# Router on the normalized rows, first tile chosen early, and the last layer's base formed in the last expert

## The diff under test

The router's products run on the turned z with the scale multiplied into its weights (wrs), and the shift comes in through one product of ones with scaled rows (wr_bias). The choice is cut in steps for each tile, tile 0's placed ahead of tile 1's normalization, and the first gather runs tile by tile. The turned pick matrices are made inside expert 0. In the last expert VectorE gates y_t and adds the residual, and that expert's result is gated before its scatter. The flag is loaded ahead of the last pair, the usual end stands inside a branch, and SyncE stores the output in four pieces.

```diff
+            for t in range(NT):
+                for half in range(2):
+                    hs = slice(half * W, (half + 1) * W)
+                    sp.wait_ge(z_ready, 3 * NT + 2 * t + half + 1)
+                    sp.dma_start(out[0, t * P:(t + 1) * P, hs], x_t[:, t, hs]).then_inc(out_stored, 16)
+            sp.wait_ge(out_stored, 16 * 2 * NT)
...
+            def z_columns(t):
+                for half in range(2):
+                    act.wait_ge(zturn_full, 2 * t + half + 1)
+                    act.activation(big_a[:, 4 * half:4 * half + 4, t * P:(t + 1) * P],
+                                   Y_B[2 * t + half][:].rearrange("p (k s) -> p k s", k=4),
+                                   ACT.Copy).then_inc(zturn_read, 1)
...
+            z_columns(0)
             splits.ahead(("rwo", 1))
             deviation(2, 1)
-            modulate_folded(2, 1, split=False)
-            for t in range(NT):
-                act.wait_ge(gap_ready, t + 1)
-                act.activation(rt[:, t, 5, 2:3], rt[:, t, 5, 0:1], ACT.Exp).then_inc(gap_exp, 1)
+            weight_gap(0)
+            z_columns(1)
             take_gate_row()
+            weight_gap(1)
...
+                def turned_put(n):
+                    act.wait_ge(putturn_full, n + 1)
+                    act.activation(put_all[:, SEQ + n * W:SEQ + (n + 1) * W], SMALL_B[:],
+                                   ACT.Copy).then_inc(putturn_read, 1)
                 splits.start_pass(p)
                 if p == 0:
-                    act.wait_ge(logits_full, 1)
+                    act.wait_ge(logits_full, NT)
...
-                        act.wait_ge(me["down_done"], pr * (2 * EHALVES) + (r + 1) * EHALVES)
+                        gated = p or (final and r == 1)
+                        if not gated:
+                            act.wait_ge(me["down_done"], pr * (2 * EHALVES) + (r + 1) * EHALVES)
...
+                            hs = slice(half * W, (half + 1) * W)
+                            if gated:
+                                act.wait_ge(me["ye_gated"], pr * 4 + (2 * r + half + 1) if p else half + 1)
+                            act.activation(ye_hi[:, hs], ye_t[:, hs] if gated else Y_B[half][:],
                                            ACT.Copy).then_inc(me["ye_ready"], 1)
...
+            overflow = experts(0)
+            with act.If(overflow < 1):
+                sqrt_table()
+                for t in range(NT):
+                    deviation(3, t)
...
+                whi, wlo = chunks(m, 2, D)
+                hs = slice(half * W, (half + 1) * W)
+                for k in range(2):
+                    ins = three_passes(banks[half][:], hf_hi[:, k0 + k, :], hf_lo[:, k0 + k, :],
+                                       whi[:, k, hs], wlo[:, k, hs], start=False, stop=(k == 1))
                 return ins
...
+            def turn_z(t):
+                pe.wait_ge(z_ready, NT * 2 + t + 1)
+                for half in range(2):
+                    turn_four(Y_B[2 * t + half], lambda j: x_t[:, t, (4 * half + j) * P:(4 * half + j + 1) * P])\
+                        .then_inc(zturn_full, 1)
+            def logits(t):
+                dst = LOGITS_B[t][:, 0:NE]
+                pe.matmul(dst, ones[:], wr_bias, start=True, stop=False)
+                for k in range(KD):
+                    if k % 4 == 0:
+                        pe.wait_ge(zturn_read, 2 * t + k // 4 + 1)
+                    ins = pe.matmul(dst, big_a[:, k, t * P:(t + 1) * P], wrs[:, k, :], start=False, stop=(k == KD - 1))
+                ins.then_inc(logits_full, 1)
+            turn_z(0)
             half_product(Y_B[3], ("rwo", 1), 1, 1).then_inc(y_full, 1)
-            pe.wait_ge(wr_loaded, 16)
-            for t in range(NT):
-                if t:
-                    turn_x(3, [t])
-                pe.wait_ge(pair_free, PAIR_AT["mod3"] + 2 * (t + 1))
-                for k in range(KD):
-                    ins = pe.matmul(TURN_B[:, t * NE:(t + 1) * NE], big_a[:, k, t * P:(t + 1) * P], wr[:, k, :],
-                                    start=(k == 0), stop=(k == KD - 1))
-            ins.then_inc(logits_full, 1)
+            pe.wait_ge(wr_scaled, 1)
+            logits(0)
             gate_row_product(3)
+            turn_z(1)
+            mask = [rt[:, t, 6, :] for t in range(NT)]
             pe.wait_ge(masks_ready, 1)
-            mask = [rt[:, t, 6, :] for t in range(NT)]
-            pe.matmul(SMALL_B[:, 0:NE], before[:], mask[0], start=True, stop=True)
-            pe.matmul(SMALL_B[:, NE:2 * NE], before[:], mask[1], start=True, stop=False)
-            pe.matmul(SMALL_B[:, NE:2 * NE], ones[:], mask[0], start=False, stop=True)
-            pe.matmul(SMALL_B[:, 2 * NE:3 * NE], ones[:], mask[0], start=True, stop=False)
-            pe.matmul(SMALL_B[:, 2 * NE:3 * NE], ones[:], mask[1], start=False, stop=True).then_inc(places_full, 1)
+            pe.matmul(places[0], before[:], mask[0], start=True, stop=True).then_inc(places_full, 1)
+            logits(1)
+            pe.matmul(places[1], ones[:], mask[0], start=True, stop=False)
...
-                pe.wait_ge(me["picks_ready"], 1)
-                gather(0, 0)
-                pe.wait_ge(me["ue_ready"], 1)
-                gather(0, 1)
-                pe.wait_ge(me["picks_ready"], 2)
-                for j in range(4):
-                    turn_four(claim(), lambda i: pick[:, (4 * j + i) * P:(4 * j + i + 1) * P]).then_inc(pair_full, 1)
...
+                def first_gather(t, half):
+                    for j in range(4):
+                        k = 4 * half + j
+                        ins = pe.matmul((SMALL_B, Y_B[0])[half][:, j * P:(j + 1) * P], x_t[:, t, k * P:(k + 1) * P],
+                                        pick[:, t * P:(t + 1) * P], start=False, stop=(t == NT - 1 and j == 3))
+                    return ins
+                if p == 0:
+                    zeros = future[:, 0:1].to_broadcast([P, W])
+                    for bank in (SMALL_B, Y_B[0]):
+                        pe.matmul(bank[:], ident_b[:], zeros, start=True, stop=False)
+                    pe.wait_ge(me["picks_ready"], 1)
+                    for half in range(2):
+                        first_gather(0, half)
+                    pe.wait_ge(masks_ready, 2)
+                    pe.matmul(places[1], before[:], mask[1], start=False, stop=True).then_inc(places_full, 1)
+                    pe.matmul(totals, ones[:], mask[0], start=True, stop=False)
+                    pe.matmul(totals, ones[:], mask[1], start=False, stop=True).then_inc(totals_full, 1)
+                    pe.wait_ge(me["picks_ready"], 2)
+                    for half in range(2):
+                        first_gather(1, half).then_inc(me["pick_full"], 1)
+                    pe.wait_ge(pair_free, PAIR_AT["turn_put2"])
...
                                 pe.wait_ge(me["ye_split"], pr * 4 + (2 * r + 1))
                             for j in range(2):
                                 m = part_of(("down", s, j))
+                                if p == 0 and pr * 2 + r == NE - 1 and s == EHALVES - 1 and j == 1:
+                                    last_down_part(Y_B[0:2], 2 * j, m, 0).then_inc(first_half_down, 1)
+                                    ins = last_down_part(Y_B[0:2], 2 * j, m, 1)
+                                    break
                                 ins = down_part(Y_B[0:2], 2 * j, m, s == 0 and j == 0, s == EHALVES - 1 and j == 1)
...
+                        def turn_put(n):
+                            if n:
+                                pe.wait_ge(putturn_read, n)
+                            else:
+                                pe.wait_ge(me["ue_ready"], 2)
+                                pe.wait_ge(me["picks_ready"], 3)
+                            turn_four(SMALL_B, lambda i: pick[:, (4 * n + i) * P:(4 * n + i + 1) * P])\
+                                .then_inc(putturn_full, 1)
                         def scatter_last(n):
                             if not scattering:
+                                turn_put(n)
                                 return
...
+            def last_norm(t):
+                st = stat[:, t, :]
...
+                for half in range(2):
+                    hs = slice(half * W, (half + 1) * W)
+                    dve.scalar_tensor_tensor(out=x_t[:, t, hs], in0=y_t[:, t, hs], scalar=st[:, 15:16],
+                                             in1=late_rows[1][:, hs], op0=ALU.mult, op1=ALU.add).then_inc(z_ready, 1)
...
+            dve.wait_ge(wr_loaded, 16)
+            dve.wait_ge(mod_folded, 3)
+            step(dve.tensor_tensor(wrs, wr, modf[:, 2, 0, :].unsqueeze(2).to_broadcast([P, KD, NE]), ALU.mult))
+            step(dve.tensor_tensor(wrb, wr, modf[:, 2, 1, :].unsqueeze(2).to_broadcast([P, KD, NE]), ALU.mult))
+            settled()
+            dve.tensor_reduce(wr_bias, wrb.rearrange("p k e -> p e k"), AX.X, ALU.add).then_inc(wr_scaled, 1)
...
+            make_diag(3)
             gated(2, 1)
```

(133 more changed lines are left out.)

85 lines of the change are left out of this document (38 added, 47 removed).

## What the kernel has to compute

```python
x = layer_norm(ALPHA * x + (1.0 + gate_m) * y, ln_g[i, 0], ln_b[i, 0])
u = x * (1.0 + scale_f) + shift_f
y = moe_swiglu(u, router_w[j], moe_w_gate[j], moe_w_up[j], moe_w_down[j])
x = layer_norm(ALPHA * x + (1.0 + gate_f) * y, ln_g[i, 1], ln_b[i, 1])
...
logits = (t @ w_router).astype(jnp.float32)
top_val, top_idx = lax.top_k(logits, TOP_K)
top_w = jax.nn.softmax(top_val, axis=-1)
combine = jnp.sum(jax.nn.one_hot(top_idx, N_EXPERTS, dtype=jnp.float32) * top_w[..., None], axis=1)
for e in range(N_EXPERTS):
    y = y + combine[:, e:e + 1] * swiglu(t, w_gate[e], w_up[e], w_down[e]).astype(jnp.float32)
```

## The kernel as it stood

| what | value |
| --- | --- |
| median of 3 runs | 1650.08 us (1646.28 to 1657.3) |
| time of the profiled execution | 1656.22 us |
| its span in the profile | 1654.1 us |
| TensorE products, busy | 1511.3 us, 91% |
| VectorE, busy | 1324.1 us, 80% |
| ScalarE, busy | 997.3 us, 60% |
| mean granted TensorE clock | 0.964 of full |
| last norm's work of VectorE, profiled | from 1637.07 us |

### Profiler output for the unedited kernel

One profiled execution on the slowest core, in us unless ns is written; L12 is line 12 of the kernel. 1 busy time (PEld: TensorE's weight loads), 2 busy tenths in 40 slices (PEclk: granted clock), 3 DMA queues, 4 the chain that ended last, 5 costly groups with the idle time before them and its releaser, 6 DMA issues.

```text
span 1654.1 us, 17528 instructions
## 1 busy us (share of the span) xinstructions
PE 1511.3 (91%) x7054; PEld 1246.7 (75%) x7054; DVE 1324.1 (80%) x1189; ACT 997.3 (60%) x905; POOL 42.0 (3%) x46
## 2 busy tenths in 40 slices
PE   2897899998878788999999999999999999999993
PEld 2675788887657566888888888888888888888882
DVE  5885688777576656988988988988988988988985
ACT  2445433434435345777777777777777777777771
POOL 0000200001100003000000000000000000000000
PEclk9998999999898789999999999999999999999997
DMA  9892578876375233999999999999999999999980
GB/s 345 299 318 69 191 256 317 291 248 210 104 245 211 77 103 121 381 352 355 394 351 349 370 359 346 360 360 350 362 365 348 360 365 346 359 365 346 360 336 28
DMA packets 162910, 482.67 MB, mean 292 GB/s; under 512 B 8844, under 2 KB 10988, under 8 KB 162820
## 3 DMA queue, kind: packets, MB, share of 16 engines
q1 hardware_dynamic: 160068, 476.18, 78.9%
q10 hardware_dynamic: 2752, 5.28, 0.9%
HBM read 480.38 MB, written 1.05 MB: 291 GB/s over the span
## 4 chain that ended last, share of the span: by engine, by line
PE 61%; DVE 9%; ACT 3%; issue 2%; DVEq 0%; ACTq 0%
PE bank L937 19%; PE bank L939 18%; PE bank L938 18%; DVE w_lo L1448 4%; PE bank L988 2%; DVE y_t L1471 1%; PE bank L1276 1%; ACT w_hi L580 1%; PE bank L1282 0%; PE bank L1283 0%; ACT big_a L613 0%; PE bank L1212 0%; PE bank L1204 0%; ACT arena L794 0%; ACT w_hi L588 0%
## 5 line engine op out<-in xcount | busy, mean ns | idle before, releaser
L1448 DVE TENSOR_TENSOR w_lo<-raw,w_hi 128x2048 fp32r<-128x2048 f32 (+1 forms) x407 | 924.3, 2299 | 117.6 <-ACT w_hi L580 90.2
L580 ACT ACTIVATE w_hi<-raw 128x2048 fp32r<-128x2048 f32 x336 | 639.9, 1919 | 173.7 <-PE bank L939 173.6
L937 PE MATMUL bank<-w_hi,l_hi 128*128 128x512 f32 (+1 forms) x1376 | 549.6, 399 | 37.9 <-DVE w_lo L1448 27.9
L939 PE MATMUL bank<-w_hi,l_lo 128*128 128x512 f32 (+1 forms) x1376 | 539.4, 392 | 0.0
L938 PE MATMUL bank<-w_lo,l_hi 128*128 128x512 f32 (+1 forms) x1376 | 539.0, 392 | 0.0
L937 PEld LDWEIGHTS bank<-w_hi,l_hi 128*128 128x128 f32 x1376 | 262.8, 191 | 94.6 <-issue 30.7
L939 PEld LDWEIGHTS bank<-w_hi,l_lo 128*128 128x128 f32 x1376 | 262.4, 191 | 56.0
L938 PEld LDWEIGHTS bank<-w_lo,l_hi 128*128 128x128 f32 x1376 | 263.1, 191 | 51.9 <-issue 0.2
L937 PE MATMUL bank<-w_hi,hf_hi 128*128 128x512 f32 x536 | 211.4, 394 | 2.2 <-DVE hf_lo L1718 1.8
L939 PE MATMUL bank<-w_hi,hf_lo 128*128 128x512 f32 x536 | 209.5, 391 | 0.0
L938 PE MATMUL bank<-w_lo,hf_hi 128*128 128x512 f32 x536 | 209.2, 390 | 0.0
(11 more groups left out here) (230 smaller groups left out, 789.2 us busy)
## 6 DMA issues: line engine op xcount, KB each, us to landing
raw<-in_moe_w_gate SPq DMA_DIRECT2D x112, 1024.0 KB, 7.2
raw<-in_moe_w_up SPq DMA_DIRECT2D x112, 1024.0 KB, 7.3
raw<-in_moe_w_down SPq DMA_DIRECT2D x112, 1024.0 KB, 7.4
raw<-in_ada_w SPq DMA_DIRECT2D x48, 1024.0 KB, 6.5
raw<-in_rec_w_in SPq DMA_DIRECT2D x16, 1024.0 KB, 5.6
raw<-in_attn_w_in SPq DMA_DIRECT2D x12, 1024.0 KB, 6.2
raw<-in_ffn_w_down SPq DMA_DIRECT2D x11, 1024.0 KB, 5.0
raw<-in_ffn_w_gate SPq DMA_DIRECT2D x10, 1024.0 KB, 5.2
```

Source lines behind the costliest of these rows:

```text
L580: act.activation(w_hi[:, m % SPLITS, :], raw[:, raw_i % SLOTS, :], ACT.Copy).then_inc(hi_ready, 1)
L937: pe.matmul(dst, hi, w_hi_k, start=start, stop=False)
L939: return pe.matmul(dst, lo, w_hi_k, start=False, stop=stop)
L1448: dve.tensor_tensor(w_lo[:, m % SPLITS, 0:n], raw[:, raw_i % SLOTS, 0:n], w_hi[:, m % SPLITS, 0:n].bitcast(F32), ALU.subtract).then_inc(ra ...
```

## A guess before measuring

TensorE was taken to set the expert stage, with the gains in the serial router and end around it: -12.5 + 1.5 - 8 + 1.5 = -17.5 us, so 1650.1 becomes 1632.5 us, range 1626 to 1643.

## On the chip

New time over old: 0.9914, so faster.

Against the kernel before on the same chips, the changed kernel took 1639.33 us (median of 9 runs, 1637.46 to 1643.75) beside 1653.42 us (median of 9, 1646.28 to 1657.3): 14.1 us less, ratio 0.9914, 95% interval 0.9895 to 0.9933. Its profiled span is 1637.3 us, against 1654.1.

A forecast was written before the change was run, and what follows sets the result against it.

The forecast's parts named there:

- three outcomes: Chances for the whole kernel: faster by over 1% 0.53, within 1% 0.43, slower by over 1% 0.04.
- The router, forecast -12.5: Ahead of the experts: fewer activations, earlier products and choice, no bank copies; first expert product at about 627.3, 12.5 us less.
- half of the logit products and half of the gather done early: In the router: half of each, with tile 0's choice, leaves the serial path, within the 12.5 us gain.
- The turns of the pick matrices inside the first expert, forecast +1.5: In expert 0: the turns cost some 2 us of TensorE, partly in gaps, so +1.5 us.
- The end, forecast -8: Behind the last down product: gated products, residuals, most of 4.00 us idle leave; smaller stores save 0.5, gating adds 0.7; some 8.
- The base (the two gated products and two residuals) in the last expert, forecast +1.5: In the last expert: 5 us of VectorE work moved in, with VectorE 80% busy, costs about 1.5 us.
- strongest way to a slower kernel: Lower granted TensorE clock early in the experts, plus VectorE's added work and branches delaying the last expert: 1655 us.

## Review

### Why the prediction was right on direction and mechanism, and 3.4 us too large

The kernel took 1639.3 us where 1632.5 was forecast with a range of 1626 to 1643, and 14.1 us less than before (ratio 0.9914, interval 0.9895 to 0.9933) where 17.5 was forecast. Of the 6.8 us between 1639.3 and 1632.5, 3.4 are the gain; the rest is the starting point, 1650.1 us in the forecast and 1653.4 beside the changed kernel. Of the three outcomes the forecast gave faster by over 1% the largest chance, 0.53; it was faster by 0.86%, which lies within 1%.

**The cause.** The change shortens two serial stretches at either side of the experts, and these gains reach the end because the six middle experts take 123.5 us each whenever they start; of 19.4 us gained in the profiles, 4.2 are paid back by a longer first and last expert. With the new router alone the kernel's ratio to before was 0.994, about 9.9 us; with the new end alone 0.9968, about 5.3 us. In the profiles the router, from the gating of tile 1 to the first expert product, fell from 32.9 to 22.3 us, and the end from 26.5 to 17.7 us.

**The router, forecast -12.5, measured -10.6 in these two profiles.** This is the term with a wrong step in it. The forecast had half of the logit products and half of the gather done early, as savings. But the row of 16 logit products that it read (3.58 us) held tile 1's alone: a float32 product is recorded as two instructions, so 16 are the eight products of one tile. Tile 0's were done early before the change too. Tile 1's still stand behind z of tile 1, and took 3.56 us again. And half of the gather was done early, but not for nothing: tile 0's share, 16 instructions, took 3.62 us just where tile 1's places were waited for, and from the masks to the first gathered half it is 6.2 us where it was 6.0. Queueing that share behind tile 1's places instead took VectorE's wait for them from 3.49 to 0.75 us and brought the first expert product only 0.8 us forward. The traces show why: the first expert product needs the gathered rows as a rounded part l_hi and a rest l_lo, and two chains end there almost together, TensorE's gathers with ScalarE's copies to l_hi, and 5.5 us of VectorE's work between the places and l_lo; in the changed kernel VectorE's ended last, by 0.57 us. Shortening one leaves the other, and moving part of VectorE's work behind l_lo was not tried. The lower clock is the other half: from 612.8 us on the logits and both gathers ran at a granted clock of 0.50 to 0.57, the 1.2 GHz level, behind 2.3 us of idle time. With 14 unread products put into that idle time the logits took 1.95 us and the first expert product came 2.0 us earlier than in the changed kernel, 1.1 us earlier than in another profile of the same router.

How sure is the shortfall of 1.9 us? The same new router took 22.3, 21.4 and 22.3 us in three profiles and the old one 32.9 and 35.7 in two, so by profiles its gain lies anywhere from 10.6 to 14.3 us, and the forecast's 12.5 among them. By many runs, the new router alone, its longer first expert included, gained 9.9 us (interval 5.6 to 14.2) where 11 were forecast, and the new end alone, its longer last expert included, 5.3 us (interval 1.8 to 8.6) where 6.5 were forecast. So the misread row is certain, but that it made up the missing 3.4 us is not shown.

The Trainium skill, in TensorE: Matmul & The Clock Gate (What's actually happening), says that the engine's clock is throttled by default and that activity releases it; the logits' 3.56 us behind the idle time and 1.95 us behind the added products agree, while the drop after the latter, with TensorE recorded as busy throughout, shows that being busy in the records was not enough here.

**The turns of the pick matrices inside the first expert, forecast +1.5, measured +2.4.** The right sign and a somewhat larger size. The forecast let part of the turns fall into gaps where w_lo keeps TensorE waiting; but those waits came to 3.0 us beside 2.8 before, so nothing was hidden in them. With the new router the first expert took 126.8 to 128.2 us in the five profiles with the turns inside it and 126.2 in the one without. Putting the turns back ahead of the experts moved the first expert product 3.5 us later and shortened the first expert by 1.6: the move is worth about 2 us net in that profile. The waits themselves are VectorE's w_lo beside GpSimd: four of them took 17.43 us there in the kernel before, 4.4 each, against a mean of 2.3. The Trainium skill, in SBUF — State Buffer (SBUF: two separate sides), has a VectorE operation with two SBUF inputs and a GpSimd operation that reads SBUF exclude each other from a shared port pair; the trace agrees that VectorE's take longer beside GpSimd's.

**The end, forecast -8, measured -8.8.** Right, with its parts: with the two gated products and residuals put back behind the experts the end took 22.0 us, so they are 4.3 of it, and no idle time of 4 us came back. That time was the flag's load and the jump behind the last expert, as forecast: with the old end put back under the new router it stood there again with 3.8 us. The earlier load and the path inside the branch were not tried one without the other. The forecast counted these gated products and residuals with 5.0 us, and they gave 4.3; the rest of the end gave 4.5 where some 3 were left in the forecast's 8.

**The base (the two gated products and two residuals) in the last expert, forecast +1.5, measured +1.8.** Right for this profile: with the base put back behind the experts the last expert returned from 123.1 to 121.3 us, and with it went a wait of 0.90 us of TensorE on hf_lo (the low part of the expert's hidden values, made by VectorE) and 0.63 us of another. But of the five profiles with the base in the last expert two took 124.7 us, 3.4 more than without it: behind the longer of these waits the granted clock fell to 0.50 to 0.66 for some 4 us. The forecast had no such price.

**The sum.** -10.6 + 2.4 - 8.8 + 1.8 = -15.2 us by the segments, and 14.1 us by the medians; the interval of the ratio, 0.9895 to 0.9933, is 11 to 17 us and holds both. The forecast's strongest way to a slower kernel was a lower clock early in the experts. In the changed kernel's profile it did not occur: the granted clock was 1.00 in every stretch that was read from 628 us to the last expert's end. It did occur in three other profiles with the new router: the clock was 0.50 for at least 2 us at the start of the first expert, and products took 0.63 us there instead of 0.39. No loss by it can be seen: in the two of them with the turns inside it the first expert took 126.9 and 126.8 us, less than the changed kernel's 127.7, and TensorE's waits for w_lo were 1.2 us where they are 3.0.

### What to carry to other kernels

Look for serial stretches at the two sides of a long streaming stage; if the stage takes the same time whenever it starts, each microsecond taken from them reaches the end, whereas work moved into the stage costs its length as soon as its engine is the one that sets it: here 4.2 of 19.4 us were paid back. Before counting "half of these products", find out from the count of instructions and the shape what one recorded group holds: here a float32 product was two instructions, and the row held one tile and not two. When two engines' chains meet at one wait, read how far apart they end before you shorten one: here it was 0.57 us. Profile the same code more than once before you put a difference of 1 or 2 us in such a stretch down to a cause. Load a branch's flag before the last long stage and put the usual path inside the branch: the two together were worth the better part of 4.5 us here.

### What the runs showed of the hardware that was not expected

- TensorE's clock fell to the lower level although it was recorded as busy 2.00 of 2.00 us in each stretch from 610 to 618 us: in the kernel with products of zeros in the idle time ahead of the router's last turn, it was 1.00 until 614 us, then 0.76 and 0.50, during float32 products of 8 and 128 columns.
- Behind a wait of about 2 us inside the last expert the clock fell in two of five profiles. Both of the kernels whose last expert took 124.7 us instead of 123.1 (the new end alone, and the turns put back ahead of the experts) waited for hf_lo as the changed kernel did (0.91 and 2.05 us). What decides was not tried. With the turns put back, the stretches behind the second wait read:

```profile
1620.00:1622.00 2.00, 1.77 (x4) 1.48 (x5) 0.17 (x1) 0.00 (x0) 0.00 (x0) 0.56 0.00 0
1622.00:1624.00 2.00, 2.00 (x7) 1.53 (x7) 0.00 (x0) 0.00 (x0) 0.00 (x0) 0.59 0.00 0
```

  and in the changed kernel the clock stayed at 1.00 there:

```profile
1614.00:1616.00 2.00, 2.00 (x9) 1.64 (x10) 0.00 (x0) 0.00 (x0) 0.00 (x0) 1.00 0.00 0
```

- The same code for the router took 32.9 us in the kernel before and 35.7 with the new end alone. The difference goes with the clock: it was 0.50 from 622 to 638 us with the new end alone, while in the kernel before it was 1.00 from 626 to 628 us and again from 632 us on. Of the 2.8 us, 1.6 are the second gather (3.64 and 2.05 us) and 1.0 the place and count products (2.29 and 1.28 us). What decides between the two was not tried; a single profile of such a stretch is good to some 2 to 3 us.
